# Spill pieces moved one base unit later in the expert stage of a decoder step

## The chip, the cores and the metric

The kernel runs on one core of a Trainium2 chip. Its time is the device time in microseconds; before the change the median of three runs is 1559.32 us (1558.52 to 1566.2). Engines are named as in the profile: PE is TensorE (its weight loads PEld), DVE VectorE, ACT ScalarE, POOL GpSimd, SP SyncE, which issues the weight loads.

## The reference

Two layers of a hybrid decoder step run over 264 tokens (256 prompt, 8 sample tokens), width 1024, all float32. Each layer has four mixing branches and then the part that matters here, a mixture of 32 experts in four groups of eight; each token takes the best group and the best two experts in it. Cut to its core:

```python
def hier_moe(x, lp):
    xf = x.reshape(m, d)
    pg = softmax(xf @ moe_wg + moe_bg);  g_w, g_idx = top_k(pg, 1)
    le_sel = (xf @ moe_we + moe_be) of the chosen group
    e_w, e_idx = top_k(softmax(le_sel), 2)
    e_w = e_w / sum(e_w) * g_w
    comb = e_w scattered over the 32 experts
    act = silu(einsum('md,edf->mef', xf, moe_w_gate)) * einsum('md,edf->mef', xf, moe_w_up)
    y = einsum('mef,efd->md', act * comb[:, :, None], moe_w_down)
    # ...
```

An expert has three matrices of 1024 x 256 (gate, up, down).

## The kernel before

The expert stage (function `moe`) works in quads of four experts, 32 token slots each. There are eight base quads, b0 to b7 (the 32 experts, first 32 slots of each), and four spill quads, s0 to s3, for tokens beyond an expert's 32 slots. A spill quad's loads carry a condition (`cond=used`): for the inputs given no expert has more than 28 tokens, so every spill load is skipped, while its matmuls and its place in all orders remain.

A quad is six pieces of weights, each loaded as four DMAs of 512 KB (one per expert): pieces 0 to 3 hold gate and up for 256 input rows each (`gate_up`), pieces 4 and 5 the down matrix (`down`). In what follows b2.1 is piece 1 of base quad 2, s0.3 piece 3 of spill quad 0. Between piece 3 and 4 ScalarE takes the silu, VectorE the product (`product`, then `unit_scales` for the next quad in order), TensorE turns the result (`turn`), ScalarE copies it out. After piece 5 ScalarE and VectorE split the output in a high and a low part (`result`, `remainder`). `combine` multiplies high and low parts of one or two quads (a group of `GROUPS`) with a 0/1 matrix of places back to the tokens, eight column blocks per group, and VectorE adds each block to `xT`.

Tokens come to the slots by `gather`: eight steps per pair of quads, five matmuls each, with one-hot matrices that VectorE writes (`one_hots`); ScalarE copies each step to `hb` (`expert_order`).

Every engine's order is written out in Python from the same tables. `spill_step(v, j)` says which spill piece stands after base piece j (0 to 3) of base quad v; `ORDER` ranks the quads by the place of their last piece, `PIECES` lists all 72 pieces in TensorE's order. I call the stretch of base quad v, with what stands between its pieces, unit v. `MERGES[v, j // 2]` puts a group's combine behind pieces j of unit v in two halves of four blocks ((v, 2): all eight after the turn). `ONE_HOTS` and `GATHERS` place and order the one-hots and gathers.

Loads come from `plan()`: base pieces go round six slots (the ring), spill pieces round two others; a load may start when the piece that used its slot before is done (`piece_done`), and SyncE issues all loads, sorted by that release, from one in-order queue. Nine base pieces (b0.0 to b1.2) are loaded ahead of or at the start of the stage; the other 39 are released by pieces of the stage. Before the first piece of each later spill quad SyncE reads that quad's expert numbers and conditions into registers (`registers`, two values for each of four experts):

```python
if release:
    sp.wait_ge(S("piece_done"), release)
if kind == "spill" and j == 0 and b:
    held = registers(b)
```

Of the kernel before, what the change touches and what calls it, by code (L numbers as in the profile page):

```python
# [24 lines left out]
KT = D_MODEL // P  # L25
# [45 lines left out]

def spill_step(v, j):

    n = 4 * (v - 1) + j
    return divmod(n, 6) if 0 <= n < 6 * SPILL_QUADS else None


# [17 lines left out]
PIECES = pieces()  # L95
GROUPS = ((0, 1), (2, 3), (4, 5), (6, 7), (8, 9), (10,), (11,))
GROUP_OF = {v: g for g, members in enumerate(GROUPS) for v in members}
MERGES = {(2, 0): 0, (3, 0): 1, (4, 0): 2, (5, 1): 3, (6, 2): 4, (7, 0): 5}
ONE_HOTS = {(1, 1): ("base", 1), (2, 2): ("spill", 1), (3, 2): ("base", 2), (4, 2): ("base", 3)}
GATHERS = (("base", 0), ("spill", 0), ("base", 1), ("spill", 1), ("base", 2), ("base", 3))  # L100


def plan():
# [1921 lines left out]
def moe(nc, A, E, l):  # L2025
# [7 lines left out]
    with E["Phase"]("moe") as ph:  # L2033
# [56 lines left out]
        def rank(kind, b):  # L2090
            return RANK_OF[kind, b]
# [30 lines left out]
        def _(pe):  # L2122
# [39 lines left out]
            def gather(kind, q, k):  # L2162
                if k == 0:
                    pe.wait_ge(S("G_ready"), GATHERS.index((kind, q)) + 1)
                if made["gather"] >= 2:
                    pe.wait_ge(S("hb_ready"), made["gather"] - 1)
                if k % 2 and made["turn"]:
                    pe.wait_ge(S("aT_ready"), made["turn"])
                for part, c in PARTS:
                    mm = pe.matmul(bank[3 - k % 2][:, 0:2 * P], xTM[:, part, P * k:P * k + P], G[:, c, :],  # L2170
                                   start=part == 0, stop=part == 4)
                mm.then_inc(S("gather_done"), 1)
                made["gather"] += 1
# [62 lines left out]
            for v in range(BASE):  # L2236
                spills = [spill_step(v, j) for j in range(4)]
                for j in range(4):
                    if v == 0:
                        for k in BEFORE_PIECE[j]:  # L2240
                            gather("base", 0, k)
                        if j == 2:
                            spread_weights()
                    gate_up("base", v, j)
                    late = spills[j] and spills[j][1] >= 4
                    if spills[j] and not late:
                        gate_up("spill", *spills[j])
                    if spills[j] and spills[j][1] == 4:
                        turn(rank("spill", spills[j][0]))
                    if (v, j // 2) in MERGES:  # L2250
                        for d in range(4 * (j % 2), 4 * (j % 2) + 4):
                            combine(MERGES[v, j // 2], d)
                    if late:
                        down(rank("spill", spills[j][0]), spills[j][1] - 4)
                    if v == 3 and j < 2:
                        for k in range(4 * j, 4 * j + 4):
                            gather("spill", 1, k)
                if v == 0:
                    for k in range(KT):
                        gather("spill", 0, k)  # L2260
                if v % 2 and v + 1 < BASE:
                    for k in range(4):
                        gather("base", (v + 1) // 2, k)
                turn(rank("base", v))
                if v % 2 and v + 1 < BASE:
                    for k in range(4, KT):
                        gather("base", (v + 1) // 2, k)
                if (v, 2) in MERGES:
                    for d in range(KT):
                        combine(MERGES[v, 2], d)  # L2270
                down(rank("base", v), 0)
                down(rank("base", v), 1)
# [4 lines left out]
        def _(act):  # L2277
# [9 lines left out]
            def expert_order(kind, q, k):  # L2287

                n = KT * GATHERS.index((kind, q)) + k
                if q:  # L2290
                    act.wait_ge(S("piece_done"), done(rank(kind, 2 * q - 1), k // 2))
                act.wait_ge(S("gather_done"), n + 1)
                nc.scalar.activation(hb[kind][:, k, :], bank[3 - k % 2][:, 0:2 * P], ACT.Copy, scale=V("g2", k))\  # L2293
                    .then_inc(S("hb_ready"), 1)
# [34 lines left out]
            for v in range(BASE):  # L2329
                spills = [spill_step(v, j) for j in range(4)]  # L2330
                for j in range(4):
                    if j == 3:
                        silu("base", v)
                    if spills[j]:
                        s, part = spills[j]
                        if part == 3:
                            silu("spill", s)
                        if part == 4:
                            turned_out(rank("spill", s))
                        if part == 5:  # L2340
                            result(rank("spill", s))
                    if v == 3 and j < 2:
                        for k in range(4 * j, 4 * j + 4):
                            expert_order("spill", 1, k)
                if v == 0:
                    for k in range(KT):
                        expert_order("spill", 0, k)
                if v % 2 and v + 1 < BASE:
                    for k in range(4):
                        expert_order("base", (v + 1) // 2, k)  # L2350
                turned_out(rank("base", v))
                if v % 2 and v + 1 < BASE:
                    for k in range(4, KT):
                        expert_order("base", (v + 1) // 2, k)
                result(rank("base", v))

        @ph.b.vector
        def _(dve):
# [77 lines left out]
            def one_hots(kind, q):  # L2436

                if GATHERS.index((kind, q)):
                    dve.wait_ge(S("gather_done"), KT * GATHERS.index((kind, q)))
                for i in range(2):  # L2440
                    at = base_slot(rank(kind, 2 * q + i))
                    cs, wide = slice(P * i, P * i + P), [P, 3, P]
                    step(tt(G[:, :, cs], C("iota").unsqueeze(1).to_broadcast(wide),
                            shifted[:, 0:3, at:at + 1].to_broadcast(wide), ALU.is_equal), "G_step")
                    for c in range(3):
                        step(stt(G[:, c, cs], C("iota"), shifted[:, 3 + c, at:at + 1], G[:, c, cs].bitcast(F32),  # L2446
                                 ALU.is_equal, ALU.add), "G_ready" if i == 1 and c == 2 else "G_step", wait=False)
# [46 lines left out]
            step(vec.tensor_copy(wt[:, 0], rtok[:]), wait=False)  # L2494
            step(tt(wt[:, 1], m[:, 6], rtok[:], ALU.mult))
            step(tt(wt[:, 2], wt[:, 1], m[:, 5], ALU.mult), "wt_ready", wait=False)
            one_hots("spill", 0)
            dve.wait_ge(S("rows_ready"), 5)
            unit_scales(0)

# [117 lines left out]
```

## Time and profile before

| | |
|---|---|
| median of 3 runs | 1559.32 us |
| profiled execution | 1555.62 us, span 1553.8 us |
| mean granted TensorE clock | 0.922 |
| PE busy | 1309.6 us (84%) |
| DVE, ACT busy | 788.6 us (51%), 336.1 us (22%) |
| loads of the SP queue | 297.35 MB, 52.0% of 16 engines' span |

The profile has a page with 40 slices of the span (digits are busy tenths; PEclk is the granted clock in tenths of 2.4 GHz) and views of the trace: tables of any stretches, the instructions in order of time with what ended the idle time before them, sums of waits, and DMA issues with their time to landing. Times within the span are microseconds from its start.

### The profile page before, as it was taken

The numbers are of one execution on the slowest core, as the hardware profiler recorded it, in microseconds if no ns is written. First come the engines' busy times: TensorE is split into PE (matmuls) and PEld (weight loads), VectorE is DVE, ScalarE is ACT, GpSimd is POOL, SyncE is SP. The second block draws the span as 40 slices with busy tenths as digits, with TensorE's granted clock in tenths as the row PEclk, the third lists the DMA queues.
The fourth block names the chain that finished last, engine by engine and source line by source line (L and its number), as shares of the span: only waits on it lengthen the run. The fifth ranks groups of instructions, "written<-read, shape, count | busy, mean of one in ns | idle before, by whom it ended". The sixth has DMA issues, their size and how long they took to land. (4 is left out here: it accounts for less than half of the span.)

```text
span 1553.8 us, 22396 instructions
## 1 busy us (share of the span) xinstructions
PE 1309.6 (84%) x8246; PEld 922.2 (59%) x8246; DVE 788.6 (51%) x1754; ACT 336.1 (22%) x662; POOL 38.3 (2%) x40
## 2 busy tenths in 40 slices
PE   5988968987889699879789889689878896898886
PEld 3966747875567544524359666569765674445243
DVE  4764665456453435332456646573664534443333
ACT  0213604110131222201111235131111212322020
POOL 0040000000000000000000400000000000000000
PEclk9998989987989799999989989899889997999898
DMA  5562012124339479999745610221262493899996
GB/s 191 157 209 68 0 45 74 49 95 166 134 121 376 183 272 367 410 405 371 289 156 163 216 54 1 54 73 54 81 223 77 160 407 136 315 381 371 410 378 263
DMA packets 90236, 309.06 MB, mean 199 GB/s; under 512 B 16400, under 2 KB 19232, under 8 KB 88352
## 3 DMA queue, kind: packets, MB, share of 16 engines
q1 hardware_dynamic: 87072, 297.35, 52.0%
q0 software_dynamic: 3072, 10.49, 2.0%
q8 instruction: 57, 0.93, 0.2%
q14 instruction: 35, 0.29, 0.1%
HBM read 404.48 MB, written 3.98 MB: 263 GB/s over the span
## 5 line engine op out<-in xcount | busy, mean ns | idle before, releaser
L576 PE MATMUL bank<-hT,reused_l 128*128 128x264 f32 x512 | 127.0, 407 | 14.2 <-PEq L276 9.7
L576 PE MATMUL bank<-hT,reused 128*128 128x264 f32 x512 | 124.9, 402 | 14.7 <-PEq L276 10.0
L576 PEld LDWEIGHTS bank<-hT,reused_l 128*128 128x128 f32 x512 | 101.6, 202 | 36.1 <-issue 11.5
L576 PEld LDWEIGHTS bank<-hT,reused 128*128 128x128 f32 x512 | 100.3, 199 | 35.7 <-issue 11.7
L2474 DVE TENSOR_TENSOR xT<-xT,bank 128x264 f32<-128x264 f32 x112 | 46.6, 428 | 71.1 <-PE bank L2226 68.8
L343 DVE TENSOR_TENSOR moe_low_l<-bank,moe_high_l 128x512 fp32r<-128x512 f32 x24 | 15.4, 685 | 50.5 <-ACT moe_high_l L2317 50.5
L343 DVE TENSOR_TENSOR moe_low<-bank,moe_high 128x512 fp32r<-128x512 f32 x24 | 15.4, 685 | 49.0 <-ACT moe_high L2317 49.0
L2170 PE MATMUL bank<-moe_G_l,xTM_l 128*128 128x256 f32 x240 | 37.5, 307 | 2.8 <-ACT hT L2293 1.4
L2225 PE MATMUL bank<-moe_Q_l,moe_high_l 128*128 128x264 f32 x96 | 30.8, 343 | 10.7 <-DVE xT L2474 5.4
L2225 PE MATMUL bank<-moe_Q,moe_high 128*128 128x264 f32 x96 | 30.2, 338 | 10.6 <-DVE xT L2474 5.2
L2170 PEld LDWEIGHTS bank<-moe_G_l,xTM_l 128*128 128x128 f32 x240 | 33.0, 205 | 10.3 <-issue 4.9
L2293 ACT ACTIVATE hT<-bank,vec 128x256 f32<-128x256 f32 x64 | 30.1, 475 | 39.5 <-PE bank L2170 38.0
L2170 PE MATMUL bank<-moe_G,xTM 128*128 128x256 f32 x240 | 36.0, 296 | 2.8 <-ACT hT L2293 1.4
L2190 PE MATMUL bank<-hold,reused 128*32 128x512 f32 x256 | 32.2, 622 | 7.1 <-DMA hold<-in_w_x 7.1
L1966 DVE TENSOR_TENSOR xT<-xT,bank 128x264 f32<-128x264 f32 x16 | 6.9, 429 | 60.5 <-PE bank L1909 60.5
L2170 PEld LDWEIGHTS bank<-moe_G,xTM 128*128 128x128 f32 x240 | 31.1, 194 | 9.9 <-issue 4.2
L2190 PE MATMUL bank<-hold_l,reused_l 128*32 128x512 f32 x256 | 32.2, 622 | 4.6 <-DMA hold_l<-in_w_x 4.6
L585 ACT COPY hold_l<-bank 128x264 f32<-128x264 f32 (+1 forms) x32 | 11.9, 376 | 109.8 <-PE bank L576 109.8
L585 ACT COPY hold<-bank 128x264 f32<-128x264 f32 (+1 forms) x32 | 11.9, 376 | 107.3 <-PE bank L576 107.3
L1877 PE MATMUL bank<-hold_l 128*128 128x264 f32 x128 | 29.5, 389 | 5.5 <-DMA hold_l<-in_w_br 3.5
L2225 PEld LDWEIGHTS bank<-moe_Q_l,moe_high_l 128*128 128x128 f32 x96 | 20.3, 212 | 23.2 <-issue 19.1
L1909 PE MATMUL bank<-mix_mixT_l,mix_wo_l 128*128 128x264 f32 x128 | 31.8, 405 | 2.7 <-DVE mix_mixT_l L1954 2.0
(1022 smaller groups left out, 2808.0 us busy)
## 6 DMA issues: line engine op xcount, KB each, us to landing
hold<-in_w_x SPq DMA_DIRECT2D x132, 512.0 KB, 11.7
hold_l<-in_w_x SPq DMA_DIRECT2D x132, 512.0 KB, 11.4
early<-in_w_x SPq DMA_DIRECT2D x96, 512.0 KB, 9.6
early_l<-in_w_x SPq DMA_DIRECT2D x96, 512.0 KB, 9.8
reused<-in_w_gate SPq DMA_DIRECT2D x32, 512.0 KB, 3.8
reused_l<-in_w_gate SPq DMA_DIRECT2D x32, 512.0 KB, 3.7
reused<-in_w_x SPq DMA_DIRECT2D x28, 512.0 KB, 12.9
branch_cst<-in_w_x SPq DMA_DIRECT2D x28, 512.0 KB, 11.6
```

What stands on the lines that cost most here:

```text
L343: return engine.tensor_tensor(low, x, high.bitcast(F32), ALU.subtract)
L576: mm = pe.matmul(E["bank"][to][:, 0:T], F["wf"][slot][:, k, :], E["hT"][:, k, :], start=k == 0, stop=k == KT - 1)
L585: nc.scalar.copy(dst, E["bank"][of][:, 0:T]).then_inc(S("gate_copied"), 1)
L1877: mm = pe.matmul(bank[4 * s + b][:, 0:T], w[s][:, 2 * b + k, :], brT[:, 2 * b + k, :], start=k == 0, stop=k == 1)
L1909: mm = pe.matmul(bank[dt % 2][:, 0:T], wo[i][:, k, :], mixT[:, k, :], start=k == 0, stop=k == KT - 1)
L1966: tt(xT[:, dt, :], xT[:, dt, :], bank[dt % 2][:, 0:T], ALU.add).then_inc(S("x_ready"), 1)
L2170: mm = pe.matmul(bank[3 - k % 2][:, 0:2 * P], xTM[:, part, P * k:P * k + P], G[:, c, :], start=part == 0, stop=part == 4)
L2190: mm = pe.matmul(bank[s][W * g:W * g + W, :], hb[kind][:, k, at:at + W], w[g][:, COLS * (k % 2):COLS * (k % 2) + COLS], start=k == 0, stop ...
L2225: pe.matmul(into, high[:, v % 2, P * d:P * d + P], Q[:, v % 2, :], start=v == GROUPS[group][0], stop=False)
L2293: nc.scalar.activation(hb[kind][:, k, :], bank[3 - k % 2][:, 0:2 * P], ACT.Copy, scale=V("g2", k))\
L2474: tt(xT[:, d, :], xT[:, d, :], bank[6 + d % 2][:, 0:T], ALU.add).then_inc(S("added"), 1)
```

## The change

The spill pieces stand one base unit later: between the pieces of b2 to b7, not of b1 to b6. With it go the quads' ranks, the order of loads and their releases (all derived), the groups' combines, the one-hots, and the gathers of the spill quads: that of s0 and s1 stood after unit 0's pieces and stands now in two halves after b1.0 and b1.1; that of s2 and s3 stood after the pieces of unit 3 and stands now after those of unit 4. The groups' members are the same ranks, but other quads.

```diff
@@ -71,7 +71,7 @@
 
 def spill_step(v, j):
 
-    n = 4 * (v - 1) + j
+    n = 4 * (v - 2) + j
     return divmod(n, 6) if 0 <= n < 6 * SPILL_QUADS else None
 
 
@@ -95,9 +95,10 @@
 PIECES = pieces()
 GROUPS = ((0, 1), (2, 3), (4, 5), (6, 7), (8, 9), (10,), (11,))
 GROUP_OF = {v: g for g, members in enumerate(GROUPS) for v in members}
-MERGES = {(2, 0): 0, (3, 0): 1, (4, 0): 2, (5, 1): 3, (6, 2): 4, (7, 0): 5}
-ONE_HOTS = {(1, 1): ("base", 1), (2, 2): ("spill", 1), (3, 2): ("base", 2), (4, 2): ("base", 3)}
-GATHERS = (("base", 0), ("spill", 0), ("base", 1), ("spill", 1), ("base", 2), ("base", 3))
+MERGES = {(2, 0): 0, (3, 1): 1, (4, 2): 2, (6, 0): 3, (7, 0): 4, (7, 2): 5}
+ONE_HOTS = {(0, 3): ("spill", 0), (1, 2): ("base", 1), (2, 2): ("base", 2), (4, 0): ("spill", 1), (5, 1): ("base", 3)}
+GATHERS = (("base", 0), ("spill", 0), ("base", 1), ("base", 2), ("spill", 1), ("base", 3))
+SPILL_GATHERS = {(1, 0): (0, 0), (1, 1): (0, 4), (4, 2): (1, 0), (4, 3): (1, 4)}
 
 
 def plan():
@@ -2252,12 +2253,10 @@
                             combine(MERGES[v, j // 2], d)
                     if late:
                         down(rank("spill", spills[j][0]), spills[j][1] - 4)
-                    if v == 3 and j < 2:
-                        for k in range(4 * j, 4 * j + 4):
-                            gather("spill", 1, k)
-                if v == 0:
-                    for k in range(KT):
-                        gather("spill", 0, k)
+                    if (v, j) in SPILL_GATHERS:
+                        q, k0 = SPILL_GATHERS[v, j]
+                        for k in range(k0, k0 + 4):
+                            gather("spill", q, k)
                 if v % 2 and v + 1 < BASE:
                     for k in range(4):
                         gather("base", (v + 1) // 2, k)
@@ -2339,12 +2338,10 @@
                             turned_out(rank("spill", s))
                         if part == 5:
                             result(rank("spill", s))
-                    if v == 3 and j < 2:
-                        for k in range(4 * j, 4 * j + 4):
-                            expert_order("spill", 1, k)
-                if v == 0:
-                    for k in range(KT):
-                        expert_order("spill", 0, k)
+                    if (v, j) in SPILL_GATHERS:
+                        q, k0 = SPILL_GATHERS[v, j]
+                        for k in range(k0, k0 + 4):
+                            expert_order("spill", q, k)
                 if v % 2 and v + 1 < BASE:
                     for k in range(4):
                         expert_order("base", (v + 1) // 2, k)
@@ -2494,7 +2491,6 @@
             step(vec.tensor_copy(wt[:, 0], rtok[:]), wait=False)
             step(tt(wt[:, 1], m[:, 6], rtok[:], ALU.mult))
             step(tt(wt[:, 2], wt[:, 1], m[:, 5], ALU.mult), "wt_ready", wait=False)
-            one_hots("spill", 0)
             dve.wait_ge(S("rows_ready"), 5)
             unit_scales(0)
 
```

On TensorE, at the start of the stage, the old order has after base piece b0.3 (from `reused`) the whole spill gather (`moe_G`), then b0's turn (`tm`) and down pieces (`first`, `hold`), then b1.0, s0.0 and b1.1 (inputs: `hT` is the base quads' tokens, `reused` as second operand the spill quads'):

```order
L2190 MATMUL bank<-reused,hT 32x512 x8
L2170 MATMUL bank<-moe_G,xTM 128x256 x40
L2199 MATMUL bank<-cst,tm 128x128 x2
L2211 MATMUL bank<-first,tm 32x512 x8
L2211 MATMUL bank<-hold,tm 32x512 x8
L2190 MATMUL bank<-hold,hT 32x512 x8
L2190 MATMUL bank<-hold,reused 32x512 x8
```

The new order at the same place:

```order
L2191 MATMUL bank<-reused,hT 32x512 x8
L2200 MATMUL bank<-cst,tm 128x128 x2
L2212 MATMUL bank<-first,tm 32x512 x8
L2212 MATMUL bank<-hold,tm 32x512 x8
L2191 MATMUL bank<-hold,hT 32x512 x8
L2171 MATMUL bank<-moe_G,xTM 128x256 x20
```

The gather has left the place between b0.3 and b0's turn; its first half follows b1.0, where s0.0 stood.

On TensorE, at the end of the stage, the old order has b7.2 (from `moe_w` and `branch_cst`), b7.3 (`early`), b7's turn, the two down pieces b7.4 and b7.5, and the last group's combine (`moe_Q`):

```order
L2190 MATMUL bank<-moe_w,hT 32x512 x2
L2190 MATMUL bank<-branch_cst,hT 32x512 x2
L2190 MATMUL bank<-early,hT 32x512 x8
L2199 MATMUL bank<-cst,tm 128x128 x2
L2211 MATMUL bank<-early,reused 32x512 x16
L2225 MATMUL bank<-moe_Q,moe_high 128x264
L2226 MATMUL bank<-moe_Q,moe_low 128x264
```

The new order at the same place, from b7.2 on:

```order
L2191 MATMUL bank<-moe_w,hT 32x512 x2
L2191 MATMUL bank<-branch_cst,hT 32x512 x2
L2200 MATMUL bank<-cst,tm 128x128 x2
L2212 MATMUL bank<-hold,tm 32x512 x8
L2191 MATMUL bank<-early,hT 32x512 x8
L2212 MATMUL bank<-hold,tm 32x512 x8
L2200 MATMUL bank<-cst,tm 128x128 x2
L2226 MATMUL bank<-moe_Q,moe_high 128x264
L2227 MATMUL bank<-moe_Q,moe_low 128x264
L2212 MATMUL bank<-early,reused 32x512 x16
```

s3's turn and its down pieces s3.4 and s3.5 (from `hold`, with `tm`) now stand around b7.3, and the combine of s3's group (eight blocks, the two rows above for each) between b7's turn and b7's down pieces.

## Rows read from the trace of the kernel before

**Rows 1.** The page's 40 slices: busy tenths of the DMA engines.

```profile
DMA  5562012124339479999745610221262493899996
```

**Rows 2.** Stretches of the second layer, units 0 to 7, then the end; columns named first.

```profile
core 0: us, PE busy (x) PEld busy (x) DVE busy (x) ACT busy (x) POOL busy (x), PEclk, DMA share, GB/s
...
1328.53:1340.38 11.85, 9.71 (x79) 6.53 (x82) 3.41 (x12) 5.71 (x11) 0.00 (x0) 1.00 1.00 395
1340.38:1365.73 25.35, 23.46 (x207) 10.30 (x202) 9.94 (x32) 5.98 (x13) 0.00 (x0) 1.00 0.69 258
1365.73:1389.46 23.73, 22.96 (x201) 9.64 (x196) 12.87 (x34) 3.37 (x7) 0.00 (x0) 1.00 1.02 391
1389.46:1430.49 41.03, 36.68 (x281) 22.31 (x276) 15.34 (x44) 11.30 (x24) 0.00 (x0) 0.92 0.99 387
1430.49:1457.34 26.85, 24.48 (x198) 9.93 (x194) 13.38 (x40) 2.29 (x5) 0.00 (x0) 0.94 1.01 390
1457.34:1495.50 38.16, 31.24 (x240) 15.57 (x236) 10.01 (x26) 7.16 (x15) 0.00 (x0) 0.91 0.97 389
1495.50:1523.73 28.23, 24.56 (x200) 11.38 (x196) 12.66 (x36) 3.75 (x8) 0.00 (x0) 0.94 1.01 396
1523.73:1541.28 17.55, 14.43 (x114) 5.01 (x106) 5.62 (x13) 1.92 (x4) 0.00 (x0) 1.00 0.79 314
1541.28:1548.03 6.75, 3.98 (x17) 3.02 (x16) 4.54 (x10) 1.07 (x2) 0.00 (x0) 0.76 0.00 0
```

**Rows 3.** Stretches of the first layer: units 4 and 5, and all eight units' sum.

```profile
657.53:682.69 25.16, 22.79 (x198) 9.47 (x194) 13.38 (x40) 2.29 (x5) 0.00 (x0) 1.00 1.02 399
682.69:723.71 41.02, 31.59 (x241) 15.92 (x236) 10.00 (x26) 7.16 (x15) 0.00 (x0) 0.88 0.96 384
...
sum 211.33, PE 183.39 PEld 87.81 DVE 83.17 ACT 41.48 POOL 0.00; mean PE 22.92 PEld 10.98 DVE 10.40 ACT 5.18 POOL 0.00
```

**Rows 4.** Stretches of the second layer cut by DMA activity.

```profile
1339.00:1349.00 10.00, 10.00 (x100) 3.07 (x95) 3.98 (x10) 1.07 (x2) 0.00 (x0) 1.00 0.33 111
...
1369.00:1420.00 51.00, 46.91 (x373) 24.06 (x374) 22.09 (x63) 8.11 (x18) 0.00 (x0) 0.93 1.02 408
...
1493.00:1498.00 5.00, 5.00 (x52) 1.54 (x48) 1.29 (x2) 1.07 (x2) 0.00 (x0) 1.00 0.62 202
```

**Rows 5.** Order of time, units 0 and 1: start, duration, engine, line, idle before.

```profile
1330.52 0.48 DVE L2460 SCALAR_TENSOR_TENSOR tm<-bank,moe_scale_l,tm 128x256 f32<-128x256 f32 x1 [2.80 <-ACT tm L2302]
...
1330.83 4.29 PE L2170 MATMUL bank<-moe_G_l,xTM_l 128*128 128x256 f32 x30 [0.93 <-ACT reused_l L2293]
...
1350.58 1.90 PE L2190 MATMUL bank<-early_l,hT 128*32 128x512 f32 x16
1352.30 1.90 PE L2190 MATMUL bank<-hold_l,reused_l 128*32 128x512 f32 x16
...
1356.75 1.45 PE L2170 MATMUL bank<-moe_G_l,xTM_l 128*128 128x256 f32 x10 [1.17 <-ACT hT L2293]
```

**Rows 6.** Order of time around skipped spill loads (SPq is SyncE's queue).

```profile
1340.71 4.99 SPq L2118 DMA_DIRECT2D hold_l<-in_w_x  x12
...
1460.13 5.42 SPq L2115 DMA_DIRECT2D reused_l<-in_w_x  x4
...
1470.34 1.21 SPq L2118 DMA_DIRECT2D hold_l<-in_w_x  x4
1471.57 3.64 PE L2190 MATMUL bank<-hold_l,reused_l 128*32 128x512 f32 x16 [4.57 <-DMA hold_l<-in_w_x]
...
699.43 3.64 PE L2190 MATMUL bank<-hold,reused 128*32 128x512 f32 x16 [7.07 <-DMA hold<-in_w_x]
```

**Rows 7.** DMA issues from 1395 to 1400: KB each, median us to landing.

```profile
reused_l<-in_w_x SPq DMA_DIRECT2D x4, 512.0 KB, 15.2
```

**Rows 8.** A down pair after a wait; TensorE's waits, total, times, longest.

```profile
1452.00 5.34 PE L2211 MATMUL bank<-early_l,tm 128*32 128x512 f32 x32 [2.11 <-issue]
...
PE bank L2225 <- DVE xT L2474: 5.4, 7, 2.8
...
PE bank L2225 <- DVE moe_low_l L343: 3.1, 1, 3.1
```

## The prediction

> **What bounds the kernel now.** I read the page's slices first. The DMA line has its nines in two runs, slices 14 to 20 and 33 to 39: the expert stages of the two layers [rows 1]. Nothing else is touched, so the question is what those two stretches wait for. The table of stretches, cut at the end of each base quad's last down piece, gives eight "units" per layer: 212.75 us in the second layer (the eight rows added) and 211.33 us in the first [rows 2, 3]. TensorE is busy in 183 to 188 us of them, the DMA engines at a share of 1.0 in five units of eight. Cut by DMA activity instead, the second layer shows full speed (408 GB/s) from 1369 to 1420, and holes: a share of 0.33 over 10 us from 1339 and 0.62 over 5 us from 1493, so 6.7 + 1.9 = 8.6 us without transfers [rows 4]. A base piece is 4 x 512 KB = 2.1 MB, 5.1 us at that rate; 39 of the 48 are loaded inside the stage, 200 us. So two chains of nearly one length are tied together: transfers of 200 us that wait for ring slots, and a TensorE order of 210 us that waits for transfers and for the other engines. A gain on one is kept only if the other gives way.
>
> No spill load moves data: the queue passes the four of one piece in 1.2 us [rows 6], where a loaded piece takes 5.1 us. TensorE runs the spill pieces' matmuls all the same. They cost time on TensorE and a place in the load queue, and no bandwidth.
>
> **The change, unit by unit.** The matmuls are the same in number. I give each unit the duration of the old unit that issues the same rows, then add or take off what differs. A piece costs TensorE 1.72 us (1352.30 minus 1350.58) [rows 5].
>
> Unit 0 loses the spill gather: 30 of its matmuls take 4.29 us, all 40 so 5.7 us [rows 5]. They hid the chain from base quad 0's fourth piece (1328.53) to its product, which ends at 1330.52 + 0.48 = 1331.0 [rows 5]. That wait of 2.5 us is now bare; transpose, copy and two down pieces follow, at most the 5.3 us that they take in the old unit, a wait for the gather's copies included (11.85 less the 6.59 to the gather's end at 1335.12). So 7.8 us at most, and 1.8 more if the clock falls: a down pair after a wait of 2.11 us took 5.34 us, where two pieces take about 3.6 at full clock [rows 5, 8]. I take 8.0 (before 11.85).
>
> Unit 1 loses four spill pieces (4 x 1.72 = 6.9), gets the gather (5.7), and loses a wait of 1.17 us in which ScalarE stood at the spill quad's activation [rows 5]: 25.35 - 6.9 + 5.7 - 1.2 = 23.0.
>
> Unit 2 now has four spill pieces, a combine group and an unhidden activation at its end, as old unit 4: 26.85 in the second layer, 25.16 in the first, where the clock stayed at 1.00 after the same wait [rows 2, 3]. The move of the spill one-hots on VectorE I cost at nothing: base quad 0's product ends at 1331.0, and the gather that needs them is due at 1328.5 + 8.0 + 1.7 = 1338.2. VectorE's whole work in old unit 0 is 3.41 us [rows 2], so some 4 us are left for them; if they take longer, unit 1 pays the difference.
>
> Unit 3 is the place that decides. It issues the rows of old unit 5, in which TensorE waited 4.57 us (second layer) and 7.07 us (first) for a spill quad's first piece [rows 6]. That piece moves no bytes; its skip stands in the queue behind a base load four pieces ahead. A DMA lands 15.2 us after issue when the stream is full [rows 7], so SyncE is held back, each issue of four taking 5.42 us; it then reads eight registers (from 1460.13 + 5.42 = 1465.55 to 1470.34, 4.8 us) and passes the four skips (1.2 us) [rows 6]. A spill quad's first piece can thus start 4 x 5.1 - 15.2 + 4.8 + 1.2 = 11.2 us after the base piece before it has landed. In the old kernel spill quad 1 met an unsaturated queue, since the hole at 1339 had left the stream late; TensorE did not wait. In the new one the second base quad's second piece (b1.1) is done at 1328.5 + 8.0 + 1.7 + 2.9 + 1.7 = 1342.8 or somewhat before, where its release came at 1345.7 (the skips from 1340.71 to 1345.70 held the queue just as long) [rows 6]. Full speed returns near 1346 instead of 1349 [rows 4], the next eight pieces (b2.1 to b3.2) take 41 us, the last lands about 1388 with some 1 us of landing, and spill quad 1's piece may start at 1399 to 1400. TensorE arrives at 8.0 + 23.0 + 26.85 = 57.85 into the stage (1386.4) plus 9.7 (1457.34 to 1467.0 in old unit 5), at 1396. Ends for the wait: 0 (as spill quad 1 before) and 7.07 (as spill quad 3 before). The walk itself gives 3 to 4; I take 4.5, by the nearest row, 4.57: 38.2 in the second layer, 41.02 - 7.07 + 4.5 = 38.5 in the first.
>
> Unit 4 is old unit 6 (28.23) with the spill-1 gather in two halves (5.7), which fill the 3.1 us wait for the spill remainder [rows 8]: 30.8. Unit 5 is old unit 1, gather at its end included: 25.35. Unit 6 is old unit 2 (23.73) plus spill quad 3's first piece behind the now full queue: bounds 0 and 7.07; TensorE comes later against the stream here, since the loads pause again when unit 3 ends late (as the hole at 1493). I take 2 and 1 for the clock: 26.7.
>
> Unit 7 grows from 17.55: ten pieces 17.2; two transposes with their copies and the group of ranks 8 and 9 in two halves, 6.5 (old unit 2's 23.73 less its ten pieces); the wait of 2.8 us for VectorE's additions that old unit 3 has after its spill quad's fourth piece [rows 8], which moves here with the same rows, and 1 for the clock; then the last spill quad alone, whose combine now stands in front of the last down pair: 6.75 us, as the final group takes from its down pair's end to its last sum (1541.28 to 1548.03) [rows 2]. Sum 34.3.
>
> Second layer: 8.0 + 23.0 + 26.85 + 38.2 + 30.8 + 25.35 + 26.7 + 34.3 = 213.2, against 212.75. First: 8.0 + 23.0 + 25.2 + 38.5 + 30.8 + 25.3 + 26.7 + 34.3 = 211.8, against 211.33. Together +0.9 us on a profiled execution of 1555.62 (span 1553.8 and 1.8 around it), which is 3.7 below the median of 1559.32; the median moves alike: **1560 us**. The last loads land about 10 us earlier, and TensorE needs those 10 us after them.
>
> One rule of the Trainium skill bears on the clock terms. The rows first: after the wait of 4.57 us a piece took 3.64 us instead of 1.90, and that unit's granted clock is 0.91 (its time at 1.2 GHz instead of 2.4) [rows 2, 6]. The Trainium skill, "TensorE: Matmul & The Clock Gate", section "Loop structure matters more than you think", says that a loop that stops for a DMA between bursts lets the array go cold, while copies by other engines do not. The trace agrees on the first half, not on the second: VectorE's waits of 2 to 3 us cost clock in one layer and not in the other [rows 2, 3]. By the rule the clock terms of units 2 and 7 would go (-1.7 and -2.0) and unit 6's would be 1.7 in each layer (+1.4): 1557.7 instead of 1560.
>
> **The rivals.** *Faster: the queue does not hold spill quads 1 and 3.* For it: spill quad 1 went unhindered before, and the spill loads now stand later. Then unit 3 loses 4.5 of wait and 2 of clock, unit 6 its 3: -9 per layer, and TensorE is bound by its own rows until the last unit. Some returns as later releases, 2 to 3 us. Against it: the load order around both is the old one, and closing the hole is what fills the queue. Time 1560 - 2 x 7 = 1546.
>
> *Slower: both spill quads meet a full queue.* One mechanism, the skip behind a held-back SyncE: in units 3 and 6, each at the size of the first layer's old wait. Unit 3 gets +2.6, unit 6 +5.1 less the 1 already taken for the clock, and a down pair at half speed +1.7 each time but once: about +6 per layer, 1572. It decides as soon as TensorE reaches the piece more than 5 us before SyncE has read the registers. For it: two such places per layer instead of one. Against it: a wait in unit 3 makes TensorE later for unit 6, which is why I count it small there.
>
> *The lead at the start survives to the end:* the new unit 1 ends 6 us earlier (31.0 into the stage against 37.2). If the last unit hid its spill pieces and the lone combine behind late loads, as the old unit 7 waits for its last pieces, 4 to 5 us per layer would stay: 1551. The last loads land too early for that by my walk.
>
> **How the numbers follow.** A measurement here tells 0.5%, 7.8 us, from no change: 1551.5 to 1567. Forecast and the last rival, whose time is on the edge, 0.58 within. Faster 0.24: the first rival 0.17 and the far half of the last 0.07. Slower 0.18: the second rival. The likeliest case alone runs from 1552 to 1567 (unit 0 at 7 to 9.6, the wait in unit 3 at 2 to 6, the clock terms at 0 to 2, two layers). The range holds both outer cases at their forecast: 1546 to 1572.
>
> **What would show it.** Right: TensorE waiting 3 to 6 us for a spill quad's first piece in unit 3, on a skipped load, and less in unit 6; the hole near 1339 shorter; the last load landing 8 to 12 us earlier against the stage's start, and the last down pair ending 10 us or more after it, behind the lone combine. Wrong: no wait on skipped loads at all (first rival), two of 5 us or more (second), or TensorE still waiting for a base load in the last unit (third).

## The result and the profile after

The changed kernel takes 1573.68 us in the median (1562.34 to 1582.21) where the kernel before, run beside it, takes 1561.03. The ratio of the mean times is 1.0061, 95% interval 1.0035 to 1.0087; the two medians alone would give 1.0081. Run again later the ratio was 1.0038 (1.0003 to 1.0072). So by the ratios the change costs about half a per cent, 6 to 10 us.

The expert stages carry this. The second layer of the changed kernel, cut into the same units as [rows 2]; the last row is the stretch from the last weight landing to the end of b7's down pair:

```profile
core 0: us, PE busy (x) PEld busy (x) DVE busy (x) ACT busy (x) POOL busy (x), PEclk, DMA share, GB/s
1344.35:1353.13 8.78, 5.70 (x38) 1.77 (x42) 6.10 (x20) 2.13 (x3) 0.00 (x0) 0.81 1.00 377
1353.13:1376.24 23.11, 22.34 (x182) 12.98 (x178) 7.49 (x22) 9.50 (x20) 0.00 (x0) 1.00 0.83 309
1376.24:1403.08 26.84, 24.47 (x198) 9.89 (x194) 13.38 (x40) 2.28 (x5) 0.00 (x0) 0.94 1.02 394
1403.08:1442.72 39.64, 30.54 (x240) 14.92 (x236) 10.00 (x26) 7.16 (x15) 0.00 (x0) 0.91 0.97 385
1442.72:1473.31 30.59, 28.71 (x241) 14.40 (x236) 15.34 (x44) 7.45 (x16) 0.00 (x0) 1.00 1.02 397
1473.31:1498.57 25.26, 23.39 (x206) 10.34 (x202) 9.95 (x32) 5.96 (x13) 0.00 (x0) 1.00 1.03 409
1498.57:1526.43 27.86, 24.88 (x201) 9.88 (x196) 10.18 (x26) 3.37 (x7) 0.00 (x0) 0.94 1.03 410
1526.43:1562.26 35.83, 30.62 (x212) 13.49 (x204) 13.74 (x35) 3.74 (x8) 0.00 (x0) 0.86 0.57 227
1548.04:1562.26 14.22, 12.41 (x86) 5.16 (x78) 6.55 (x15) 1.82 (x4) 0.00 (x0) 0.88 0.00 0
```

The first layer, units 2, 3, 6 and 7 and the same last stretch (answering [rows 3]):

```profile
601.77:628.61 26.84, 24.47 (x199) 9.90 (x194) 13.38 (x40) 2.29 (x5) 0.00 (x0) 0.94 1.02 405
628.61:666.93 38.32, 31.40 (x241) 15.69 (x236) 10.01 (x26) 7.16 (x15) 0.00 (x0) 0.91 0.99 390
...
723.23:752.11 28.88, 24.46 (x200) 9.69 (x196) 10.19 (x26) 3.37 (x7) 0.00 (x0) 0.94 1.03 410
752.11:786.52 34.41, 29.55 (x213) 13.08 (x204) 13.83 (x35) 3.75 (x8) 0.00 (x0) 0.90 0.60 239
775.62:786.52 10.90, 9.83 (x48) 4.51 (x48) 5.29 (x12) 0.64 (x2) 0.00 (x0) 0.69 0.00 0
```

The last stretch of the kernel before, in both layers:

```profile
767.34:769.30 1.96, 1.92 (x16) 0.42 (x16) 0.00 (x0) 0.00 (x0) 0.00 (x0) 1.00 0.00 0
...
1539.32:1541.28 1.96, 1.92 (x16) 0.42 (x16) 0.00 (x0) 0.00 (x0) 0.00 (x0) 1.00 0.00 0
```

The stages are 215.03 and 217.91 us, against 211.33 and 212.75: 8.9 us more. They split into two parts: the time from b0.3's end to the last landing, and the tail behind it. The landing came 5.3 and 7.1 us sooner (767.34 - 557.97 = 209.4 before, 775.62 - 571.49 = 204.1 after; 210.8 and 203.7 in the second layer). The tail grew from 2.0 to 10.9 and 14.2. The change did help the loads, and TensorE did not follow.

Where TensorE stood, in order of time (SPq is SyncE's queue; in brackets the idle time before a row and what ended it). The first three rows are around s1.0 in the second layer, as [rows 6] showed for s3.0; then s1.0 in the first layer, s3.0 in both, the start of unit 0, and the end of unit 7. A spill piece has 16 matmuls; a row here or below that counts fewer shows only the first part of its piece, and the wait in the brackets is the piece's:

```profile
1407.66 5.66 SPq L2116 DMA_DIRECT2D reused_l<-in_w_x  x4
1418.13 1.25 SPq L2119 DMA_DIRECT2D hold_l<-in_w_x  x4
1419.39 3.62 PE L2191 MATMUL bank<-hold_l,reused_l 128*32 128x512 f32 x16 [6.65 <-DMA hold_l<-in_w_x]
...
642.87 1.08 PE L2191 MATMUL bank<-hold,reused 128*32 128x512 f32 x4 [4.59 <-DMA hold<-in_w_x]
...
740.93 1.94 PE L2191 MATMUL bank<-hold,reused 128*32 128x512 f32 x8 [3.66 <-DMA hold<-in_w_x]
...
1514.86 1.83 PE L2191 MATMUL bank<-hold_l,reused_l 128*32 128x512 f32 x8 [2.23 <-DMA hold_l<-in_w_x]
...
1346.88 0.44 PE L2200 MATMUL bank<-cst,tm 128*128 128x128 f32 x2 [2.53 <-DVE tm L2457]
1347.87 3.54 PE L2212 MATMUL bank<-first_l,tm 128*32 128x512 f32 x16 [0.56 <-ACT tm L2308]
...
1551.82 0.44 PE L2200 MATMUL bank<-cst,tm 128*128 128x128 f32 x2
1553.36 0.36 PE L2226 MATMUL bank<-moe_Q_l,moe_high_l 128*128 128x264 f32 x1 [1.10 <-issue]
...
1557.90 4.36 PE L2212 MATMUL bank<-early_l,reused_l 128*32 128x512 f32 x32
```

SyncE's last issue of b4.0 ends at 1407.66 + 5.66 = 1413.32; the first skip stands at 1418.13. The 4.8 us between are the place of the eight register reads (register instructions are not shown as rows; in a_regs below the reads stand elsewhere, and the gap is gone), and TensorE waited through them. At the end, from b7's turn (1552.26) to its down pair (1557.90), stand 5.6 us of s3's combine, with no load left to hide it.

The profiled executions differ by more than the stages, 1574.7 against 1553.8 us of span. Of those 20.9 us, 12.2 lie outside the expert stages, in code that the change does not touch (1111.2 against 1099.0; "outside" is counted up to the first matmul of b0.0 and from the end of b7.5, so that the 15 us per layer from b0.0 to b0.3 are in neither sum). That part proved to be a matter of the execution, as the second profiles below show; so the stages are the sharper measure, and I give them beside each ratio. Each row of stages below comes from one profile.

### The profile page after: what moved, and what is told of

Read it like the earlier page. It is cut to its first block and busy times, and to the rows that moved or that the text cites. A ratio compares the mean times of both kernels' runs of the same rounds, so it can differ in the third digit from the quotient of the medians.

```text
span 1574.7 us, 22406 instructions
## 1 busy us (share of the span) xinstructions
PE 1324.8 (84%) x8246; PEld 925.9 (59%) x8246; DVE 788.4 (50%) x1754; ACT 336.4 (21%) x662; POOL 38.3 (2%) x40
## 5 line engine op out<-in xcount | busy, mean ns | idle before, releaser
L1878 PE MATMUL bank<-hold 128*128 128x264 f32 x128 | 32.3, 415 | 6.2 <-DMA hold<-in_w_br 4.3
L586 ACT COPY hold<-bank 128x264 f32<-128x264 f32 (+1 forms) x32 | 11.9, 375 | 112.7 <-PE bank L577 112.7
L1910 PE MATMUL bank<-mix_mixT,mix_wo 128*128 128x264 f32 x128 | 30.2, 390 | 4.1 <-DMA mix_wo<-in_w_out 2.1
```

The costliest lines, as they stand in the source:

```text
L586: nc.scalar.copy(dst, E["bank"][of][:, 0:T]).then_inc(S("gate_copied"), 1)
L1878: mm = pe.matmul(bank[4 * s + b][:, 0:T], w[s][:, 2 * b + k, :], brT[:, 2 * b + k, :], start=k == 0, stop=k == 1)
L1910: mm = pe.matmul(bank[dt % 2][:, 0:T], wo[i][:, k, :], mixT[:, k, :], start=k == 0, stop=k == KT - 1)
```

## The experiments

"Stages" is the sum of both layers, from b0.3's end to b7.5's; "landing" the last load's, counted from b0.3's end; "tail" from there to b7.5's end, each for layers 1 and 2. Ratios are to the kernel before, run beside.

| run | ratio (95% interval) | stages | landing | tail |
|---|---|---|---|---|
| before | 1 | 424.1 | 209.4, 210.8 | 2.0, 2.0 |
| before_again | one run | 425.0 | 210.4, 210.6 | 2.0, 2.0 |
| after, first | 1.0061 (1.0035 to 1.0087) | 432.9 | 204.1, 203.7 | 10.9, 14.2 |
| after_again | 1.0038 (1.0003 to 1.0072) | 431.4 | 205.6, 203.2 | 11.2, 11.4 |
| a_regs | 0.9977 (0.9951 to 1.0003) | 415.7 | 200.1, 200.3 | 7.7, 7.6 |
| a_noq | 0.9964 (0.9942 to 0.9986) | 419.4 | 199.6, 197.9 | 10.8, 11.0 |
| a_gather0 | 1.0047 (1.0021 to 1.0073) | 431.6 | 203.4, 202.6 | 11.2, 14.4 |
| a_merge | 0.9975 (0.9949 to 1.0000) | 418.6 | 203.1, 202.8 | 5.5, 7.2 |
| b_regs | 0.9979 (0.9946 to 1.0012) | 417.7 | 206.8, 207.0 | 2.0, 2.0 |
| b_merge | 1.0034 (1.0011 to 1.0057) | 427.3 | 212.2, 208.0 | 3.7, 3.4 |
| b_rm | 0.9974 (0.9950 to 0.9998) | 419.7 | 207.0, 207.0 | 3.7, 2.0 |
| c_rm | 0.9903 (0.9872 to 0.9934) | 408.7 | 199.5, 200.9 | 5.0, 3.4 |
| c_rmg | 0.9905 (0.9874 to 0.9937) | 408.8 | 199.4, 199.7 | 4.7, 4.9 |
| c_last | 0.9882 (0.9843 to 0.9921) | 407.7 | 201.8, 199.9 | 2.7, 3.4 |

**Register reads early (a_regs).**

```diff
-                if kind == "spill" and j == 0 and b:
-                    held = registers(b)
...
+                if kind == "spill" and j == 5 and b + 1 < SPILL_QUADS:
+                    held = registers(b + 1)
```

> The changed kernel with one edit: the eight register reads for the next spill quad stand on SyncE behind the skipped loads of the spill quad before (after s0.5, s1.5, s2.5), not between a base load and s1.0, s2.0, s3.0. Theory A (the loss sits in TensorE's chain: it waits for a skipped load behind a held-back queue and 4.8 us of register reads): the waits for s1.0 go from 4.6 and 6.65 us to 0 and about 2, those for s3.0 from 3.7 and 2.2 to 0, with the half-speed pieces behind them; 12 to 20 us less over both layers, ratio to the kernel before 0.994 to 0.999. Theory B (the stream of loads sets the end, TensorE's waits lie beside it): the waits go, base loads are waited for instead, under 4 us less, ratio 1.003 to 1.007. Theory C (the loss is in what surrounds the waits: the bare product in unit 0 and the lone combine at the end): the waits go, but at most half of the time comes back, ratio 1.000 to 1.003.

Unit 3 of both layers, then unit 6 of both (columns as in the stretches above):

```profile
626.25:658.00 31.75, 28.87 (x241) 14.75 (x236) 9.99 (x26) 7.15 (x15) 0.00 (x0) 1.00 1.03 411
...
1394.27:1426.31 32.04, 28.90 (x240) 14.79 (x236) 10.00 (x26) 7.16 (x15) 0.00 (x0) 1.00 1.03 411
...
715.13:740.30 25.17, 23.25 (x197) 9.13 (x188) 10.18 (x26) 3.37 (x7) 0.00 (x0) 1.00 1.03 411
...
1485.94:1509.69 23.75, 23.00 (x197) 9.34 (x188) 10.18 (x26) 3.37 (x7) 0.00 (x0) 1.00 1.03 410
```

And SyncE's queue at the place of s1.0, second layer:

```profile
1397.69 5.39 SPq L2114 DMA_DIRECT2D reused_l<-in_w_x  x4
1403.40 1.21 SPq L2117 DMA_DIRECT2D hold_l<-in_w_x  x4
```

The skips now follow b4.0's issue after 0.3 us. Units 3 and 6 lose 22.0 us over both layers (134.7 to 112.7), clock included (0.91 and 0.94 to 1.00): TensorE waits for s1.0 not at all in the first layer and 0.70 us in the second, and for s3.0 in neither. Unit 5 gives 4.6 us back, with waits of up to 2.1 us for other skipped loads. The stages lose 17.3 us, and the ratio lies where theory A put it. The same matmuls in the same order thus cost 0.8% less by the ratios (1.0061 to 0.9977) once the reads stand elsewhere: what the reads held up was the price, not the pieces.

**No spill loads at all (a_noq).** Left out: the conditional loads, their reads, and TensorE's wait for them.

```diff
+                if kind == "spill":
+                    continue
...
-                if use > (slot in IN_MIX):
+                if use > (slot in IN_MIX) and ORDER[v][0] == "base":
```

> The changed kernel without the conditional loads of the spill quads and without the register reads; TensorE does not wait for them (it multiplies what lies in slots 6 and 7; no token uses a spill quad with these inputs, so the sums stay the same). It is the bound of all that SyncE's queue costs. Theory A: a little beyond the run with early registers, since the 1.2 us of four skips go too: ratio 0.991 to 0.998, and the loads are issued some 20 us of SyncE time sooner per layer without landing much earlier. Theory B: ratio 1.003 to 1.007. Theory C: 1.000 to 1.003.

No better than the reads early: the ratios overlap, and the stages are 3.7 us longer. TensorE now comes early enough to wait for base loads b6.5 and b7.0 (unit 7 then has a granted clock of 0.87), in front of a tail of 10.8 and 11.0 us:

```profile
1499.20 1.92 PE L2210 MATMUL bank<-early_l,reused_l 128*32 128x512 f32 x16 [1.41 <-DMA early_l<-in_w_x]
...
1504.32 1.94 PE L2189 MATMUL bank<-reused_l,hT 128*32 128x512 f32 x8 [3.20 <-DMA reused_l<-in_w_x]
```

So of all that the queue costs, the place of the reads was what counted; the skips themselves, 1.2 us for four, can stay. That it would gain "a little beyond" the reads early is not borne out.

**Gather back in unit 0 (a_gather0).**

```diff
-ONE_HOTS = {(0, 3): ("spill", 0), (1, 2): ("base", 1), (2, 2): ("base", 2), (4, 0): ("spill", 1), (5, 1): ("base", 3)}
+ONE_HOTS = {(1, 2): ("base", 1), (2, 2): ("base", 2), (4, 0): ("spill", 1), (5, 1): ("base", 3)}
...
-SPILL_GATHERS = {(1, 0): (0, 0), (1, 1): (0, 4), (4, 2): (1, 0), (4, 3): (1, 4)}
+SPILL_GATHERS = {(4, 2): (1, 0), (4, 3): (1, 4)}
...
+                if v == 0:
+                    for k in range(KT):
+                        gather("spill", 0, k)
...
+            one_hots("spill", 0)
```

> The changed kernel with one part undone: the gather of spill quads 0 and 1 (and its one-hots) stand again between b0.3 and b0's turn. Units 0 and 1 together were 30.3 and 31.9 us in the changed kernel; here 11.85 + 17.4 = 29.3, since the gather hides the 2.5 us from the fourth piece to the product and the down pair stays at full clock. Theories A and B: what is gained at the start meets the wait for s1.0, which grows by as much; ratio 1.004 to 1.007. Theory C: 1 to 2.6 us per layer stay, ratio 1.003 to 1.005.

Units 0 and 1 are 29.13 us in both layers (30.28 and 31.89 after), and s1.0 is waited for longer by 2.6 and 0.9 us:

```profile
638.75 1.94 PE L2191 MATMUL bank<-hold,reused 128*32 128x512 f32 x8 [7.17 <-DMA hold<-in_w_x]
...
1417.30 1.08 PE L2191 MATMUL bank<-hold_l,reused_l 128*32 128x512 f32 x4 [7.51 <-DMA hold_l<-in_w_x]
```

The stages stay (431.6), the ratio too. The wait ends at nearly the same time after b0.3's end as before (72.8 and 73.2 us, against 71.4 and 75.0), so what is won ahead of it is waited out.

**Last two groups made one (a_merge).**

```diff
-GROUPS = ((0, 1), (2, 3), (4, 5), (6, 7), (8, 9), (10,), (11,))
+GROUPS = ((0, 1), (2, 3), (4, 5), (6, 7), (8, 9), (10, 11))
...
-MERGES = {(2, 0): 0, (3, 1): 1, (4, 2): 2, (6, 0): 3, (7, 0): 4, (7, 2): 5}
+MERGES = {(2, 0): 0, (3, 1): 1, (4, 2): 2, (6, 0): 3, (7, 0): 4}
```

> The changed kernel with the last two groups made one: the combine of s3 no longer stands alone between b7's turn and b7's down pair, but with b7's own after it. Theories A and C: the 6 us from b7's turn to its down pair go, the pair runs at full clock (1.7 less), the final group takes 1 to 2 us more: 5 to 6 us less per layer, ratio 0.999 to 1.000. Theory B: b7's down pair waits for its loads, which land 11 to 14 us before that pair ends in the changed kernel, so it gains too, since 6 us are less than that: the run tells A and C from a stream that lands later once TensorE runs sooner, ratio 1.003 or more.

Unit 7 falls from 34.41 and 35.83 to 28.50 and 30.14 us. In the second layer turn and down pair, where the 5.6 us stood:

```profile
1538.01 0.44 PE L2200 MATMUL bank<-cst,tm 128*128 128x128 f32 x2
1540.19 3.64 PE L2212 MATMUL bank<-early_l,reused_l 128*32 128x512 f32 x32 [1.74 <-DVE moe_low_l L344]
```

The stages lose 14.3 us, 11.6 of them in unit 7; the time behind the second stage grows by 0.7 us (12.47 to 13.17). The tail shrinks and the landing stays at 203 us, as A and C expect and B does not. The ratio is better than expected, by about 0.2%.

**The same two edits in the kernel before (b_regs, b_merge, b_rm).** The diffs are those above; in b_merge the entry `(7, 0): 5` goes.

> The kernel before with the register reads moved in the same way (behind s0.5, s1.5 and s2.5), so that the wait for s3.0 in its unit 5 (7.1 us in the first layer, 4.6 in the second, a piece at half clock behind each) goes. Theory A, sharpened by the runs so far (TensorE's waits count where TensorE's chain reaches the end after the last load, and not where the loads are the later chain): before's last down pair ends 2.0 us after its last load lands, so the waits turn into waits for base loads in units 6 and 7; only what the loads win by the closed hole at 1493 stays, 0 to 4 us over both layers, ratio 0.997 to 1.000. Rival (every wait for a skipped load costs its length in either kernel): 14 to 16 us less, ratio 0.990 to 0.992.

> The kernel before with its last two groups made one (there they are base quads 6 and 7; b6's combine stood between b7.0 and b7.2). Theory A: that combine lay beside loads that TensorE waited for anyway, and the final group after the last down pair now carries two quads: 0.5 to 1.5 us more per layer, ratio 1.000 to 1.003, where the same edit took 14 us from the changed kernel. Rival (the merge saves a combine's matmuls and additions wherever it is done): 8 to 14 us less, ratio 0.991 to 0.996.

> The kernel before with both edits, register reads early and the last two groups one. The changed kernel with both stood at 0.9903 and its two stages at 408.7 us; the kernel before with the reads alone at 417.7, its last down pair 2.0 us behind the last load. Theory (the move of the spill pieces is worth something, but only once its own two costs are gone, because it lets the loads land 7 us earlier): the loads set before's end, so both edits together give no more than the reads alone: stages 415 to 420, ratio 0.996 to 1.001. Rival (the two edits carry the whole gain and the move adds nothing): stages near 409, ratio 0.988 to 0.992.

b_regs, end of the second layer: the wait for s3.0 (4.57 us in [rows 6]) has become 1.17, and b7's down pieces now wait for their own loads.

```profile
1468.92 1.50 PE L2190 MATMUL bank<-hold_l,reused_l 128*32 128x512 f32 x12 [1.17 <-DMA hold_l<-in_w_x]
...
1532.78 3.26 PE L2211 MATMUL bank<-early_l,reused_l 128*32 128x512 f32 x16 [1.60 <-DMA early_l<-in_w_x]
1537.85 1.92 PE L2211 MATMUL bank<-early_l,reused_l 128*32 128x512 f32 x16 [1.81 <-DMA early_l<-in_w_x]
```

The tail is 2.0 again. The stages lose 6.4 to 7.3 us, against the two profiles of the kernel before: more than the 0 to 4 expected (the loads land 2.6 and 3.8 us sooner) and at most about half of the rival's 14 to 16; the ratio, 0.9979, lies where the theory put it. b_merge gains nothing: 1.0034, just above the range expected, its b7.5 waiting 2.2 and 3.15 us for its load and then taking 3.64 and 3.39 us instead of 1.92. In b_rm both edits together (419.7) give no more than the reads alone. The merge that takes 14 us from the changed kernel is worth nothing where the loads end the stage.

**The changed kernel with both (c_rm), with the gather back too (c_rmg), and with one combine moved (c_last).** The last edit is `(7, 0): 4` to `(7, 1): 4`.

> The changed kernel with both edits: register reads early and the last two groups made one. With the reads early alone the last down pair still ended 7.7 us after the last landing, 6 of them the lone combine; the merge alone took 14 us with the waits in place. Theory A: the loads land with the stage's start as before the merge (200 us), TensorE comes 5 us earlier to the end of each layer and still 2 us after the last load: 8 to 12 us less than with the reads alone, ratio 0.989 to 0.993. Rival (the two gains are one and the same slack): no more than the better of the two, ratio 0.996 to 0.999.

> As the run before (reads early, last groups one), and the gather of spill quads 0 and 1 back between b0.3 and b0's turn, with its one-hots. In the run with this part alone undone, units 0 and 1 got 1.0 and 2.8 us shorter and the wait for s1.0 longer by 2.6 and 0.9. Now s1.0 is not waited for: theory A: 1 to 3 us less per layer than the run before if TensorE still ends after the last load, 0 if the loads have become the later chain; ratio 0.987 to 0.993. Rival: the gather in front of b0's turn delays b2.1's release and with it the stream: 2 to 4 us more than the run before.

> The changed kernel with reads early and the last groups one (as two runs before), and one more edit: the combine of ranks 8 and 9 (s2 and b6) stands behind b7.2 and b7.3, not behind b7.0 and b7.1, where TensorE waited 2.8 us for VectorE's additions, which stand behind the product of s3. Theory: TensorE ends that kernel 3.4 to 5.0 us after the last landing, so up to 2.8 us per layer are to be had; in the new place the additions stand behind b7's product, 1 to 1.5 us of wait, but what it delays (s3.5, b7's turn) is the end itself: 0 to 2 us less per layer, ratio 0.987 to 0.991. Rival: the stall beside base loads was free, the one behind b7's product is not: 1 to 3 us more per layer, ratio 0.992 to 0.995.

c_rm: most of the two gains adds up. Against the first profile after it is 24.2 us of stages, where the edits alone gave 17.3 and 14.3; by the ratios 1.58%, where they gave 0.84 and 0.86. So its rival, one slack counted twice, falls. b_rm and c_rm differ by the change under study alone (the move of the spill pieces with all that goes with it): 419.7 against 408.7 us of stages, 0.9974 against 0.9903. The change is worth 11 us of stages, 0.7% by the ratios, once the reads and the lone combine are out of its way.

c_rmg: no difference to c_rm. Units 0 and 1 gain 2.7 us in each layer, and the wait for s1.0 is back (2.5 and 3.2 us, where c_rm had none and 1.7). The ratio lies in the theory's range, but for a reason that neither theory nor rival gave; it is a_gather0's answer once more. The first two rows are c_rmg's in both layers, the last is c_rm's in the second:

```profile
636.73 3.59 PE L2191 MATMUL bank<-hold,reused 128*32 128x512 f32 x16 [2.50 <-DMA hold<-in_w_x]
...
1405.02 3.44 PE L2191 MATMUL bank<-hold_l,reused_l 128*32 128x512 f32 x16 [3.17 <-DMA hold_l<-in_w_x]
...
1406.30 1.92 PE L2191 MATMUL bank<-hold_l,reused_l 128*32 128x512 f32 x16 [1.71 <-DMA hold_l<-in_w_x]
```

c_last: unit 7 falls from 32.53 and 31.68 to 29.65 and 30.29 us, 4.3 together, although TensorE now waits in it for three base loads (b7.0, b7.1 and b7.2; in c_rm for b7.0 alone):

```profile
1498.44 1.92 PE L2191 MATMUL bank<-reused_l,hT 128*32 128x512 f32 x16 [1.56 <-DMA reused_l<-in_w_x]
1503.53 1.92 PE L2191 MATMUL bank<-hold_l,hT 128*32 128x512 f32 x16 [1.45 <-DMA hold_l<-in_w_x]
1508.51 0.62 PE L2191 MATMUL bank<-moe_w_l,hT 128*32 128x512 f32 x2 [1.34 <-DMA branch_cst<-in_w_x]
```

The stages fall by 1.0 only, as units 3, 5 and 6, which stand ahead of the edit, took 3.1 us more in this profile than in c_rm's. Its median, 1540.61 us, is the best of all and beats both kernels; that it beats c_rm is not shown, as the intervals overlap.

**Both kernels again (after_again, before_again).** Unaltered.

> The changed kernel once more, unaltered, for a second profile. The stage is 215.0 and 217.9 us in the first one, and what lies outside the two stages 1111.2 us, against 211.3, 212.8 and 1099.0 in the profile of the kernel before. If the stage carries the difference: the two stages again 214 to 219 us each, the waits for s1.0 between 4 and 8 us, those for s3.0 between 2 and 4, with the outside anywhere from 1099 to 1120, where the unchanged outside of the other kernels' profiles lay; ratio 1.003 to 1.009. If the difference was one of executions: stages near 212, ratio 0.998 to 1.003.

> The kernel before once more, for a second profile: stages of 211 to 213 us as in the first one, and an outside that need not be 1099.0 us again. If the outside differs by several us from one execution to the next, the 12.2 us between the outsides of the two first profiles are no effect of the change.

The waits of after_again for s1.0 and s3.0, in the first layer and in the second:

```profile
631.58 3.64 PE L2191 MATMUL bank<-hold,reused 128*32 128x512 f32 x16 [4.45 <-DMA hold<-in_w_x]
...
729.91 3.30 PE L2191 MATMUL bank<-hold,reused 128*32 128x512 f32 x16 [3.78 <-DMA hold<-in_w_x]
...
1403.96 3.64 PE L2191 MATMUL bank<-hold_l,reused_l 128*32 128x512 f32 x16 [7.35 <-DMA hold_l<-in_w_x]
...
1499.77 1.92 PE L2191 MATMUL bank<-hold_l,reused_l 128*32 128x512 f32 x16 [1.08 <-DMA hold_l<-in_w_x]
```

The sums of both stages repeat within 1.5 us (432.9 and 431.4; 424.1 and 425.0), a single layer's stage of the changed kernel within 3.3 (217.9 and 214.6). What lies outside them does not: 1111.2 and 1096.0 us for the changed kernel, 1099.0 and 1102.1 for the one before. The second pair has it the other way round, so an effect of the change outside is not shown, and 12 us are within what one kernel alone varies. That leaves 6 to 9 us in the stages, which is what the ratios say.

## Why the prediction was right, and where it fell short

The mechanism was right and the sum short. By its ratio the changed kernel stands at 1.0061 x 1559.32 = 1568.8 us, inside the range (1546 to 1572) and 8.8 above the time forecast. That was close: the median itself, 1573.68, is 1.7 above the range's end, as much as the kernel before, run beside, stood above the 1559.32 from which the forecast started. The likeliest case, no change beyond 0.5%, had 0.58, and the first measurement lies just beyond that, the second (1.0038) within. The sum forecast 0.9 us more; the stages took 7.7 more in the mean of the two profiles of each kernel (432.2 against 424.5). Forecast and measured, mean of two profiles, layer 1 / layer 2:

| unit | forecast | measured |
|---|---|---|
| 0 | 8.0 | 7.9 / 8.8 |
| 1 | 23.0 | 23.1 / 23.1 |
| 2 | 25.2 / 26.85 | 26.8 / 26.0 |
| 3 | 38.5 / 38.2 | 38.4 / 40.3 |
| 4 | 30.8 | 30.5 / 30.6 |
| 5 | 25.3 | 25.7 / 25.8 |
| 6 | 26.7 | 29.0 / 26.4 |
| 7 | 34.3 | 34.4 / 35.3 |

- **Unit 3, the place that decides:** right in place and cause; a_regs shows both. The size taken, 4.5 us for "the nearest row", held in the first layer (4.59 and 4.45) and not in the second, where it was 6.65 and 7.35, near the other bound of 7.07. Taking the lower of two measured waits for both layers was the choice that failed. The walk itself held in the first layer: it let s1.0 start 70.5 to 71.5 us after b0.3's end and TensorE arrive at 67.5, and they came at 71.4 and 66.8. In the second they came at 75.0 and 68.4. There the issues of b3.4, b3.5 and b4.0, which the reads stand behind, began 1.3 us later and took longer (rows below, first layer, then second: 10.8 and 13.1 us from first to last; 10.9 and 12.6 in after_again). Why the queue was slower there is not settled.

```profile
626.14 5.80 SPq L2116 DMA_DIRECT2D early<-in_w_x  x8
631.99 4.90 SPq L2116 DMA_DIRECT2D reused<-in_w_x  x4
...
1400.25 7.37 SPq L2116 DMA_DIRECT2D early_l<-in_w_x  x8
1407.66 5.66 SPq L2116 DMA_DIRECT2D reused_l<-in_w_x  x4
```

- **Unit 6:** taken at 2 of wait and 1 of clock, measured 3.66 and 3.78 (first layer), 2.23 and 1.08 (second). The reason given for a small wait, that unit 3's makes TensorE late, is half true: the loads did pause (385 and 397 GB/s in units 3 and 4 of the second layer), but the stream was full again by unit 5 (409). The longer the first wait of a layer was, the shorter its second: together they are 8.3, 8.2, 8.9 and 8.4 us, where the forecast had 4.5 + 2 = 6.5.
- **Clock:** unit 2 fell to 0.94 in three of four stages, unit 0 to 0.80 or 0.81 in three of four; the forecast had unit 2 at full clock in the first layer and 8.0 for unit 0 with hardly any of the 1.8 us that a fall would cost. These waits stand for VectorE's product or for no record at all ("issue"), not for a load, and their length does not tell which way the clock goes: in unit 2 the same 2.11 us stand before a pair of 5.34 us in three stages and of 3.64 in the fourth. The Trainium skill, as weighed in the prediction ("TensorE: Matmul & The Clock Gate", "Loop structure matters more than you think"), says that VectorE's copy out of PSUM does not let the array go cold; its example is a loop in which the next matmuls follow at once. Unit 0 is another case, in which TensorE stood 2.53 us for VectorE's product, and it measures a fall: 3.54 us for a down piece that takes 1.90.
- **Unit 7 and the end:** right. The lone combine took 5.6 us (6.75 forecast) and the tail was the forecast 10 us or more; a_merge shows what it cost. The loads landed 5.3 and 7.1 us sooner, not 8 to 12; with the reads early (a_regs) they landed 9.3 and 10.5 sooner, so the reads had held them too.
- **Edits costed at nothing or as gathers (units 1, 4, 5):** within 0.5 us.
- **The rivals:** the first (no wait) is refuted by the waits, and the 14 us at which it priced them are near the 17.3 that a_regs gets back. The second was half of what happened: its wait in unit 3 in one layer, and not its 5 us in unit 6. Its price was added up wrongly: 2.6 + 5.1 - 1 + 1.7 is 8.4 us per layer, not about 6, so that it would have stood at 1577, beyond the range's end of 1572. The third did not occur: in unit 7 no base load was waited for.

The three terms that carry the shortfall are unit 3 in the second layer (+2.1), unit 6 in the first (+2.3) and unit 2's clock in the first (+1.6): waits at a queue, and the clock behind waits.

## What to carry to other kernels

When loads and compute are two chains of nearly one length, split the stage into "last landing" and "tail": the split says which edits can pay, and the same merge was worth 14 us in one kernel and nothing in the other. Anything that an in-order DMA queue must do for a later item (reading registers, testing conditions) belongs where the queue is ahead of its consumers. A move that helps one chain and loses on the other is not yet a bad move: here it lost 0.5% alone, and with the reads early and the last groups merged the kernel stood 1.0 to 1.2% under the one before, of which those two edits give the old order only 0.3% (b_rm).

## What the runs showed of the hardware

- **Eight reads on SyncE, 4.8 us.** With them between b4.0's issue and the first skip, TensorE waited up to 7.35 us for s1.0; with them behind s0.5, s1.5 and s2.5 (a_regs) it waited 0.70 us at most, the gap to the skip is 0.3 us, and the loads land 3.4 to 4.0 us sooner (204.1 and 203.7 to 200.1 and 200.3).
- **The clock can fall without a long wait.** In the lone combine TensorE never stood more than 1.1 us, yet the down pair behind it took 4.36 us where two pieces take about 3.6; in the first layer the granted clock of the last 10.9 us was 0.69. It need not fall: with the same lone combine the last 7.7 us of a_regs's first layer kept 1.00. Merged, in a_merge, the pair ran in 3.64.
- **Unchanged code varies more than the change.** Outside the expert stages, where only the final group of the merged kernels differs (0.7 us), these 14 profiles ran from 1096.0 to 1120.4 us; the sum of both stages of one kernel repeats within 1.5.
